# A scheduling edit around the seam between the gate/up products and the down products of a SwiGLU, on one NeuronCore

## The chip, the core and the metric

The kernel is one program on one core of a Trainium2 chip. The metric is the device time of one execution in microseconds (us), the median of several. Engines: PE is TensorE's matmul, PEld its weight load, ACT is ScalarE, DVE is VectorE, POOL is GpSimd, SP is the queue that issues most of the DMAs.

## The reference, cut to what matters

```python
def swiglu(x, w_gate, w_up, w_down):
    return (jax.nn.silu(x @ w_gate) * (x @ w_up)) @ w_down

x = x + 0.5 * swiglu(rmsnorm(x, ffn1_norm), ffn1_w_gate, ffn1_w_up, ffn1_w_down)
u = rmsnorm(x, mix_norm);  proj = u @ w_in          # then RG-LRU and SSD heads
x = x + concat([lru_out, ssd_out], -1) @ w_out
x = x + 0.5 * swiglu(rmsnorm(x, ffn2_norm), ffn2_w_gate, ffn2_w_up, ffn2_w_down)
```

There are 1,032 token columns (1,024 of a prompt and 8 of decoding), a model width of 1,024 and a hidden width of 2,816. All is float32. The edit touches only the two SwiGLU stages (called 1 and 2 here), which run the same code.

## The kernel before, in words

**Precision.** Each float32 product is made of three reduced ones: an operand is split into a high part (ACT copies it, rounded) and a low part (float32 minus high part, on POOL for weights and on DVE for tokens), and PE runs low weight x high token, high x high, high x low.

**Groups of seven products.** A SwiGLU is a sequence of `NGT` = 28 groups, q = 0 to 27. The first `NG` = 20 make gate and up; the last 8 make the down projection in two blocks of four (q = 20 to 23 and q = 24 to 27). Each group is a 2x2 block product by seven half-size products, always in the order p1, p2, p6, p5, p7, p3, p4 (`ORDER`), each of 24 matmuls (line 997). I number a product by o = 7q + n, n its place in that order: group 19 holds o = 133 to 139 and group 20 holds 140 to 146. A group's weight operands are four quarter blocks of two raw tiles (landed by DMA) and three sums of them, which DVE makes with four instructions in `weight_sums(f, q)` (lines 1800 to 1806). ACT makes the high part of operand o (`operand_high`, line 1339), POOL the low one (line 761, semaphore `op_ready`), in strict order of o, in a ring of six buffers: ACT takes operand o + 6 once product o is done.

**PSUM.** The seven products go to three two-bank areas, so PE waits for reads of them. In groups below 20 ACT copies p1, p6 and p5 out (`part`, line 1375) and DVE joins p2, p7 and p3 to the copies (`corners`, line 1825), then scales p4 (line 1845). p4 of such a group waits on PE for DVE's join of p7. In down groups DVE adds every product into the residual (line 1890), and on PE p6 waits for the read of p1, p7 for that of p6, p3 for that of p5, p4 for that of p7.

**Slots.** The tokens of the down groups are parts of the hidden array, which was stored to DRAM. They come back in `load_slot(f, o)` into 8 slots, numbered o = 0 to 13 (seven for each block). ACT makes the high part of a slot (`slot_high`, line 1381), DVE the low part (`slot_low`, line 1871). On PE, p1, p2, p6, ... of group 20 wait for `slot_low` of slots 0, 1, 2, ..., and group 24 for slots 7 to 13 likewise.

**Order.** Every engine has its instructions in one written order. On ACT, `slots_after` says after which product's step (in `group`) a slot is split. On DVE, `between` and `hooks` put work behind the read of a named product; in `corners` the hooks "p2", "p6" and "p5" all run right behind the join of p2, ahead of the join of p7. `weight_sums(f, q)` also waits until operand 7q - 2, the p3 of the group before, is split (line 1799), since it overwrites the three sum tiles that p6, p7 and p3 are split from. On SP, `down` issues weights (`down_weights`), slots, hidden stores and reloads of the residual (`x_again`).

After the 28 groups, six remaining hidden tiles (`PLAIN`) are multiplied plainly (line 867): DVE splits them in `hidden_low` (line 1875), and the first plain unit waits for tile after tile, each worth nine matmuls.

Of the kernel before, what the change touches and what calls it, by code (L numbers as in the profile page):

```python
# [17 lines left out]
KT = DM // P  # L18
# [19 lines left out]
NG = FT - 2  # L38
# [162 lines left out]
def build(nc, ins, outs):  # L201
# [13 lines left out]
    with ExitStack() as ctx:  # L215
# [42 lines left out]
        def result_tiles(f, q):  # L258
            return f.u if q % 2 else f.g[(q // 2 + 1) % 2]
# [214 lines left out]
        def sync(sp):  # L474
# [42 lines left out]
            def down_weights(f, src, q):  # L517
                b, side = divmod(q - NG, SIDES)
                group_weights(f, q, [src[2 * side + n, :, 8 * b * P:8 * (b + 1) * P] for n in range(2)])

            def store_hidden(f, i):
                sp.wait_ge(*f.h_ready.past(i + 1))
                for n in range(2):
                    sp.dma_start(d.hidden[:, 2 * i + n, :], f.u[n][:]).then_inc(f.h_stored.sem, 16)
                if 1 <= i <= MIXED:
                    sp.wait_ge(*f.h_mixed.past(i))
                    sp.dma_start(d.hidden_mix[:, i - 1], f.part).then_inc(f.mix_stored.sem, 16)
# [43 lines left out]
            def x_again(f, src, m):  # L571
                sp.dma_start(f.again[m], src[:, m, :]).then_inc(x_landed[m], 16)

            def down(f, x_src, src):
                tag = f.tag
                load_slot(f, 0)
                for m in range(2):
                    x_again(f, x_src, m)
                store_hidden(f, NG // 2 - 1)
                for m in range(2, 4):  # L580
                    x_again(f, x_src, m)
                down_weights(f, src, NG)
                for o in range(1, 5):
                    load_slot(f, o)
                down_weights(f, src, NG + 1)
                for o in range(5, SLOTS):
                    load_slot(f, o)
                down_weights(f, src, NG + 2)
                store_hidden(f, NG // 2)
                for m in range(4, 6):  # L590
                    x_again(f, x_src, m)
                sp.wait_ge(*f.h_stored.past(32 * (NG // 2 + 1)))
                for m in range(6, KT):
                    x_again(f, x_src, m)
                for q in range(NG + 3, NG + SIDES + 1):
                    down_weights(f, src, q)
                for o in range(SLOTS, 7 * BLOCKS):
                    load_slot(f, o)
                for q in range(NG + SIDES + 1, NGT):
                    down_weights(f, src, q)  # L600
                sp.wait_ge(*f.op_ready.past(NOPS))
                for m in range(2):
                    load(("d" + tag, m))
                for t in range(N_LAST):
                    load_hidden(f, t)
                for m in range(2, KT):
                    load(("d" + tag, m))
                    if tag == "1" and m >= 4:
                        keep(m - 4)
# [664 lines left out]
        def scalar(act):  # L1274
# [109 lines left out]
                act.wait_ge(*f.h_landed[t].past(16))  # L1384
                act.activation(f.hh[t][:], f.hr[t][:], ACT.Copy).then_inc(f.hid_hi.sem, 1)

            next_slot = 7 * (NG + SIDES - 1) + 1
            slots_after = {7 * (NG - 1) + n: o for o, n in enumerate((0, 1, 3, 4, 5, 6, 7, 14))}
            slots_after.update({next_slot + o - SLOTS: o for o in range(SLOTS, 7 * BLOCKS)})

            def group(f, q, extra=None):
# [339 lines left out]
        def vector(dve):  # L1731
# [76 lines left out]
            def scale(tile):  # L1808
                return dve.tensor_tensor(tile[:], tile[:], rstd[:], ALU.mult)
# [85 lines left out]
            def groups(f, extra):  # L1895
                def opening():
                    dve.wait_ge(*f.taken.past(4))
                    norm_ready(f)
                    scale(f.g[0][0])

                first = {"p2": opening, "p6": lambda: scale(f.g[0][1]).then_inc(f.scaled.sem, 1),
                         "p5": lambda: (scale(f.u[0]), scale(f.u[1])), "p7": lambda: product(f, 0, 0),
                         "p3": lambda: (product(f, 0, 1), weight_sums(f, 1))}
                def even(q):
                    def more():
                        if q // 2 <= MIXED:
                            hidden_mixes(f, q // 2)
                        if extra.get(q):
                            extra[q]()

                    return {"p2": lambda: product(f, q // 2, 0), "p6": lambda: product(f, q // 2, 1),
                            "p5": lambda: weight_sums(f, q + 1), "p7": more}

                def odd(q):
                    return {"p6": lambda: weight_sums(f, q + 1), "p5": extra.get(q)}

                for q in range(NG):
                    if q:
                        last_corner(f, q - 1)
                    between = first if q == 0 else odd(q) if q % 2 else even(q)  # L1920
                    if q == NG - 1:
                        between = {"p2": lambda: slot_low(f, 0), "p5": lambda: weight_sums(f, NG), "p7": lambda: slot_low(f, 1),
                                   "p3": lambda: slot_low(f, 2)}
                    corners(f, q, between)
                last_corner(f, NG - 1)
                slot_low(f, 3)

                def last_scale():
                    dve.drain()
                    scale(result_tiles(f, NG - 1)[0])  # L1930

                hooks = {NG: {"p1": lambda: slot_low(f, 4), "p2": lambda: slot_low(f, 5), "p6": lambda: slot_low(f, 6)},
                         NG + 1: {"p1": last_scale, "p2": lambda: end_corner(f, NG - 1), "p6": lambda: product(f, NG // 2, 0),
                                  "p5": lambda: product(f, NG // 2, 1)},
                         NG + 2: {"p6": lambda: slot_low(f, 7)},
                         NG + SIDES - 1: {"p6": lambda: slot_low(f, 8), "p5": lambda: slot_low(f, 9), "p4": lambda: slot_low(f, 10)},
                         NG + SIDES: {"p1": lambda: slot_low(f, 11), "p6": lambda: slot_low(f, 12), "p5": lambda: slot_low(f, 13)},
                         NGT - 1: {"p5": lambda: hidden_low(f, 0), "p7": lambda: hidden_low(f, 1),
                                   "p3": lambda: (hidden_low(f, 2), hidden_low(f, 3))}}
                for q in range(NG, NGT):  # L1940
                    between = dict(hooks.get(q, {}))
                    if q < NGT - 1:
                        between["p7"] = lambda q=q: weight_sums(f, q + 1)
                    down_group(f, q, between)
                for t in range(4, N_LAST):
                    hidden_low(f, t)

            def residual(f, m):
# [540 lines left out]
```

## Time and profile before

| what | us |
|---|---|
| median of 3 runs | 2097.86 (2097.81 to 2098.3) |
| the profiled execution, its own time | 2098.3 |
| its span | 2096.6 |
| PE busy | 2082.2 (99%) |
| DVE busy | 1473.5 (70%) |
| POOL busy | 950.2 (45%) |
| ACT busy | 865.9 (41%) |

The profiled execution's time is 1.7 us above its span, which is what lies around the span, and 0.44 us above the median. Stage 1's groups 0 to 27 run from 57.97 to 624.4 us of the span, stage 2's from 1451.27 to 2017.7 us.

### The profile page before, as it was taken

How to read it: one execution, taken by the hardware profiler on the slowest of the kernel's cores; microseconds unless marked ns; L12 is line 12 of the kernel's file. 1: busy time of each engine (PE TensorE's matmuls, PEld its weight loads, DVE VectorE, ACT ScalarE, POOL GpSimd, SP SyncE). 2: the span in 40 equal slices, each digit the busy share in tenths (PEclk: the TensorE clock that was granted, in tenths of full speed). 3: DMA queues.
4: the chain of work that ended last, by engine and by line, in shares of the span. 5: the costliest groups of instructions: out<-in, count | busy, mean ns of one | idle time of the engine just before them, and what ended most of it. 6: DMA issues, size and time to landing. Idle time of an engine off the chain costs nothing.

```text
span 2096.6 us, 37492 instructions
## 1 busy us (share of the span) xinstructions
PE 2082.2 (99%) x15762; PEld 2051.4 (98%) x15762; DVE 1473.5 (70%) x1361; ACT 865.9 (41%) x1288; POOL 950.2 (45%) x580
## 2 busy tenths in 40 slices
PE   9999999999999999999999999999999999999998
PEld 9999999999999999999999999999999999999998
DVE  7878667676644568878788596786766766675546
ACT  7433333352422235678786540124333333352324
POOL 4644445456643222352534552324544444464650
PEclk9999999999999999999999999999999999999999
DMA  5133232363523322310112422131223222456132
GB/s 174 62 122 122 82 121 102 142 223 122 182 84 106 115 81 101 123 54 32 54 43 75 149 81 94 48 125 61 108 95 109 110 106 88 176 182 226 58 122 81
DMA packets 83383, 227.48 MB, mean 109 GB/s; under 512 B 9608, under 2 KB 18312, under 8 KB 83216
## 3 DMA queue, kind: packets, MB, share of 16 engines
q1 hardware_dynamic: 82064, 224.56, 30.1%
q8 instruction: 125, 2.05, 0.4%
q10 hardware_dynamic: 1152, 0.52, 0.1%
q14 instruction: 42, 0.34, 0.1%
HBM read 162.05 MB, written 63.17 MB: 107 GB/s over the span
## 4 chain that ended last, share of the span: by engine, by line
PE 92%; DVE 3%; ACT 2%; DVEq 1%; issue 1%; DMA 0%; ACTq 0%; POOL 0%; SPq 0%; POOLq 0%
PE banks L997 54%; PE banks L867 28%; PE banks L911 3%; PE banks L1267 2%; PE banks L1178 0%; ACT gate_a L1543 0%; PE banks L1025 0%; PE banks L1032 0%; PE banks L1038 0%; PE banks L1174 0%; PE banks L1156 0%; ACT gate_x L1543 0%; PE banks L1148 0%; DVE decay L2213 0%; DVEq L2178 0%
## 5 line engine op out<-in xcount | busy, mean ns | idle before, releaser
L867 PE MATMUL banks<-u_hi,w_lo 128*128 128x344 f32 x864 | 285.8, 331 | 0.6 <-DVE lru_even L1748 0.3
L867 PE MATMUL banks<-u_hi,w_hi 128*128 128x344 f32 x864 | 275.9, 319 | 0.0
L867 PE MATMUL banks<-u_lo,w_hi 128*128 128x344 f32 x864 | 275.7, 319 | 0.0
L740 POOL TENSOR_TENSOR w_lo<-w_raw,w_hi 128x1024 fp32r<-128x1024 f32 (+1 forms) x68 | 167.1, 2457 | 166.4 <-DVE xbc L2184 123.6
L738 POOL TENSOR_SCALAR w_hi<-w_raw 128x1024 fp32r<-128x1024 f32 (+1 forms) x59 | 67.4, 1142 | 342.3 <-PE banks L867 274.6
L867 PEld LDWEIGHTS banks<-u_hi,w_lo 128*128 128x128 f32 x864 | 162.4, 188 | 7.4 <-issue 4.9
L867 PEld LDWEIGHTS banks<-u_hi,w_hi 128*128 128x128 f32 x864 | 162.4, 188 | 5.1 <-issue 4.3
L867 PEld LDWEIGHTS banks<-u_lo,w_hi 128*128 128x128 f32 x864 | 162.4, 188 | 0.0
L997 PE MATMUL banks<-mix_hi,w_lo 128*128 128x258 f32 x864 | 158.1, 283 | 0.0
L997 PE MATMUL banks<-mix_hi,w_hi 128*128 128x258 f32 x864 | 157.9, 283 | 0.0
L997 PE MATMUL banks<-mix_hi,w 128*128 128x258 f32 x832 | 151.5, 283 | 0.0
L997 PEld LDWEIGHTS banks<-mix_hi,w_lo 128*128 128x128 f32 x864 | 134.1, 190 | 0.0
L997 PEld LDWEIGHTS banks<-mix_hi,w_hi 128*128 128x128 f32 x864 | 133.8, 189 | 0.0
L1825 DVE TENSOR_TENSOR up<-banks,up 128x516 f32<-128x516 f32 x60 | 41.6, 694 | 128.6 <-PE banks L997 128.6
L761 POOL TENSOR_TENSOR w_lo<-w_sum,w_lo 128x512 fp32r<-128x512 f32 x58 | 82.9, 1430 | 105.1 <-ACT w_lo L1339 105.1
L761 POOL TENSOR_TENSOR w_hi<-w_sum,w_hi 128x512 fp32r<-128x512 f32 x56 | 78.1, 1395 | 112.1 <-ACT w_hi L1339 112.1
L997 PE MATMUL banks<-x_hi,w 128*128 128x258 f32 x704 | 128.7, 283 | 0.0
L997 PEld LDWEIGHTS banks<-mix_hi,w 128*128 128x128 f32 x832 | 128.6, 189 | 0.0
L761 POOL TENSOR_TENSOR w<-w_sum,w 128x512 fp32r<-128x512 f32 x54 | 80.0, 1483 | 101.1 <-ACT w L1339 100.9
L997 PE MATMUL banks<-mix_lo,w_lo 128*128 128x258 f32 x432 | 122.6, 284 | 0.0
L997 PE MATMUL banks<-mix_lo,w_hi 128*128 128x258 f32 x432 | 122.5, 283 | 0.0
L997 PE MATMUL banks<-mix_lo,w 128*128 128x258 f32 x416 | 117.7, 283 | 0.0
(374 smaller groups left out, 6677.3 us busy)
## 6 DMA issues: line engine op xcount, KB each, us to landing
w_raw<-in_gate_up SPq DMA_DIRECT2D x46, 512.0 KB, 4.1
hidden<-up SPq DMA_DIRECT2D x44, 516.0 KB, 3.6
raw<-in_gate_up SPq DMA_DIRECT2D x40, 512.0 KB, 4.1
w_raw<-in_w_in SPq DMA_DIRECT2D x36, 512.0 KB, 4.1
hidden_mix<-hidden_part SPq DMA_DIRECT2D x16, 1032.0 KB, 4.8
slot_raw<-hidden_mix SPq DMA_DIRECT2D x16, 1032.0 KB, 5.8
slot_raw<-hidden SPq DMA_DIRECT2D x12, 1032.0 KB, 6.8
raw<-in_down SPq DMA_DIRECT2D x16, 512.0 KB, 4.6
```

The lines of the kernel that those rows point to most:

```text
L738: pool.tensor_scalar(w_hi[s][:, 0:n], w_raw[s][:, 0:n], 1.0, 0.0, ALU.mult, ALU.add)
L740: pool.tensor_tensor(w_lo[s][:, 0:n], w_raw[s][:, 0:n], w_hi[s][:, 0:n].bitcast(F32), ALU.subtract).then_inc(split, 1)
L761: pool.tensor_tensor(to[:, 1, :], src, to[:, 0, :].bitcast(F32), ALU.subtract).then_inc(f.op_ready.sem, 1)
L867: end = pe.matmul(out[:, c, 0:CH], w[s][:, k * P:(k + 1) * P], x[kx][:, c * CH:(c + 1) * CH], start=(first and n == 0), stop=(last and n = ...
L911: end = pe.matmul(at[:, c, :], w[s][:, k * P:(k + 1) * P], x, start=(k == 0 and n == 0), stop=(k == KT - 1 and n == 2))
L997: end = pe.matmul(out[:, c, :], w[:, part, k * P:(k + 1) * P], x[:, cols], start=(opens and k == 0 and i == 0), stop=(k == 3 and i == 2), ...
L1267: end = pe.matmul(piece_bank(m, here), w[m][:, k * P:(k + 1) * P], x[k][:, here], start=(k == 0 and n == 0), stop=(k == n_last - 1 and n = ...
L1825: dve.tensor_tensor(halved(tile), bank, halved(tile), ALU.add).then_inc(f.ev.sem, 1)
```

## The change

It moves work on three engines, in both stages. On SP, the weights of group 20 are issued ahead of a hidden store and two `x_again`, the weights of group 21 ahead of slots 1 to 4, and `x_again` 4 and 5 go behind a wait for the stores. On ACT, the slots are split after later products: slot 0 after o = 136 and not 133, slot 1 after 137 and not 134, slots 2 to 6 two steps later than before, slot 7 four steps sooner (143, not 147), slots 8 to 13 two steps later. On DVE, `weight_sums(q + 1)` of the down groups goes from behind the read of p7 to behind that of p2 (behind p3 for q = 20 and 24), the scaling and products of the last hidden pair go from group 21 into group 20, some slots' low parts move by one or more reads, and only the first plain hidden tile is split ahead of the last group's p4.

```diff
@@ down(f, x_src, src), on SP
                 for m in range(2):
                     x_again(f, x_src, m)
+                down_weights(f, src, NG)
                 store_hidden(f, NG // 2 - 1)
                 for m in range(2, 4):
                     x_again(f, x_src, m)
-                down_weights(f, src, NG)
-                for o in range(1, 5):
-                    load_slot(f, o)
                 down_weights(f, src, NG + 1)
-                for o in range(5, SLOTS):
+                for o in range(1, SLOTS):
                     load_slot(f, o)
                 down_weights(f, src, NG + 2)
                 store_hidden(f, NG // 2)
-                for m in range(4, 6):
-                    x_again(f, x_src, m)
                 sp.wait_ge(*f.h_stored.past(32 * (NG // 2 + 1)))
-                for m in range(6, KT):
+                for m in range(4, KT):
                     x_again(f, x_src, m)
@@ scalar engine, ACT
-            next_slot = 7 * (NG + SIDES - 1) + 1
-            slots_after = {7 * (NG - 1) + n: o for o, n in enumerate((0, 1, 3, 4, 5, 6, 7, 14))}
+            first_slot, next_slot = 7 * (NG - 1) + 3, 7 * (NG + SIDES - 1) + 3
+            slots_after = {first_slot + n: n for n in range(SLOTS)}
             slots_after.update({next_slot + o - SLOTS: o for o in range(SLOTS, 7 * BLOCKS)})
@@ groups(f, extra), on DVE
                     if q == NG - 1:
-                        between = {"p2": lambda: slot_low(f, 0), "p5": lambda: weight_sums(f, NG), "p7": lambda: slot_low(f, 1),
+                        between = {"p2": lambda: slot_low(f, 0), "p6": lambda: weight_sums(f, NG), "p7": lambda: slot_low(f, 1),
                                    "p3": lambda: slot_low(f, 2)}
...
-                def last_scale():
+                def last_pair():
                     dve.drain()
                     scale(result_tiles(f, NG - 1)[0])
+                    end_corner(f, NG - 1)
-                hooks = {NG: {"p1": lambda: slot_low(f, 4), "p2": lambda: slot_low(f, 5), "p6": lambda: slot_low(f, 6)},
-                         NG + 1: {"p1": last_scale, "p2": lambda: end_corner(f, NG - 1), "p6": lambda: product(f, NG // 2, 0),
-                                  "p5": lambda: product(f, NG // 2, 1)},
-                         NG + 2: {"p6": lambda: slot_low(f, 7)},
-                         NG + SIDES - 1: {"p6": lambda: slot_low(f, 8), "p5": lambda: slot_low(f, 9), "p4": lambda: slot_low(f, 10)},
-                         NG + SIDES: {"p1": lambda: slot_low(f, 11), "p6": lambda: slot_low(f, 12), "p5": lambda: slot_low(f, 13)},
-                         NGT - 1: {"p5": lambda: hidden_low(f, 0), "p7": lambda: hidden_low(f, 1),
-                                   "p3": lambda: (hidden_low(f, 2), hidden_low(f, 3))}}
+                hooks = {NG: {"p1": lambda: slot_low(f, 4), "p2": lambda: slot_low(f, 5), "p6": lambda: slot_low(f, 6),
+                              "p5": last_pair, "p7": lambda: product(f, NG // 2, 0),
+                              "p3": lambda: (product(f, NG // 2, 1), weight_sums(f, NG + 1))},
+                         NG + 1: {"p7": lambda: slot_low(f, 7)},
+                         NG + SIDES - 1: {"p7": lambda: slot_low(f, 8), "p3": lambda: slot_low(f, 9),
+                                          "p4": lambda: slot_low(f, 10)},
+                         NG + SIDES: {"p1": lambda: slot_low(f, 11), "p6": lambda: slot_low(f, 12), "p5": lambda: slot_low(f, 13),
+                                      "p3": lambda: weight_sums(f, NG + SIDES + 1)},
+                         NGT - 1: {"p3": lambda: hidden_low(f, 0)}}
                 for q in range(NG, NGT):
                     between = dict(hooks.get(q, {}))
-                    if q < NGT - 1:
-                        between["p7"] = lambda q=q: weight_sums(f, q + 1)
+                    if q not in (NG, NG + SIDES, NGT - 1):
+                        between["p2"] = lambda q=q: weight_sums(f, q + 1)
                     down_group(f, q, between)
-                for t in range(4, N_LAST):
+                for t in range(1, N_LAST):
                     hidden_low(f, t)
```

## Rows read from the trace of the kernel before

**Rows 1.** The page, parts 1 and 2: span, PE, granted clock
```profile
span 2096.6 us, 37492 instructions
...
PE 2082.2 (99%) x15762; PEld 2051.4 (98%) x15762; DVE 1473.5 (70%) x1361; ACT 865.9 (41%) x1288; POOL 950.2 (45%) x580
...
PEclk9999999999999999999999999999999999999999
```

**Rows 2.** PE's waits over the whole span: total, times, longest
```profile
PE banks L1012 <- POOL later L725: 1.8, 1, 1.8
...
PE banks L997 <- issue: 1.6, 4, 0.6
```

**Rows 3.** The chain that ended last, stage 1: start, us, what, matmuls
```profile
57.97 415.36 PE banks L997 x3456
473.95 3.12 PE banks L997 x24
477.25 147.28 PE banks L997 x1224
```

**Rows 4.** PE in order of time: starts of p7, p3 and p4 of group 19
```profile
453.00 0.28 PE L997 MATMUL banks<-mix_hi,w_lo 128*128 128x258 f32 x1
...
455.89 0.28 PE L997 MATMUL banks<-x_hi,w 128*128 128x258 f32 x1
...
458.77 0.40 PE L997 MATMUL banks<-mix_hi,w 128*128 128x258 f32 x2
```

**Rows 5.** ACT in order of time, from the p5 step of group 19
```profile
453.20 0.60 ACT L1375 ACTIVATE up<-banks 128x516 f32<-128x516 f32 x1 [1.20 <-PE banks L997]
453.70 2.01 ACT L1407 ACTIVATE gate<-gate 128x1032 f32<-128x1032 f32 x2
...
456.13 1.92 ACT L1381 ACTIVATE slot_hi<-slot_raw 128x2064 fp32r<-128x2064 f32 x1
457.95 0.61 ACT L1339 ACTIVATE w_lo<-raw 128x512 fp32r<-128x512 f32 x1
```

**Rows 6.** DVE in order of time, groups 19 to 21
```profile
447.86 0.69 DVE L1825 TENSOR_TENSOR up<-banks,up 128x516 f32<-128x516 f32 x1 [3.63 <-PE banks L997]
448.48 2.30 DVE L1871 TENSOR_TENSOR slot_lo<-slot_raw,slot_hi 128x2064 fp32r<-128x2064 f32 x1
...
452.98 0.69 DVE L1806 TENSOR_TENSOR w_sum<-raw,w_sum 128x512 f32<-128x512 f32 x1
456.16 0.70 DVE L1825 TENSOR_TENSOR up<-banks,up 128x516 f32<-128x516 f32 x1 [2.49 <-PE banks L997]
456.78 2.99 DVE L1871 TENSOR_TENSOR slot_lo<-slot_raw,slot_hi 128x2064 fp32r<-128x2064 f32 x1
...
477.85 1.45 DVE L1800 TENSOR_TENSOR w_sum<-w_raw 128x512 f32<-128x512 f32 x1
...
482.62 1.48 DVE L1890 SCALAR_TENSOR_TENSOR x_again<-banks,x_again 128x516 f32<-128x516 f32 x2
...
487.11 2.39 DVE L1809 TENSOR_TENSOR up<-up,rstd 128x1032 f32<-128x1032 f32 x1
...
490.18 1.02 DVE L1853 TENSOR_TENSOR up<-up,rstd 128x516 f32<-128x516 f32 x1
...
495.76 1.23 DVE L1815 TENSOR_TENSOR up<-gate,up 128x1032 f32<-128x1032 f32 x1
```

**Rows 7.** POOL in order of time: low parts of operands
```profile
445.81 1.30 POOL L761 TENSOR_TENSOR w<-w_raw,w 128x512 fp32r<-128x512 f32 x1 [2.13 <-ACT w L1339]
...
464.23 3.35 POOL L761 TENSOR_TENSOR w<-raw,w 128x512 fp32r<-128x512 f32 x1
...
477.45 1.30 POOL L761 TENSOR_TENSOR w_lo<-w_raw,w_lo 128x512 fp32r<-128x512 f32 x1
```

**Rows 8.** SP's queue in order of time: the load of slot 1
```profile
444.55 0.38 SPq L544 DMA_DIRECT2D slot_raw<-hidden  x1
```

**Rows 9.** DVE, stage 1: group 22's p2 read; the plain tiles
```profile
509.34 0.70 DVE L1890 SCALAR_TENSOR_TENSOR x_again<-banks,x_again 128x516 f32<-128x516 f32 x1 [2.10 <-PE banks L997]
...
623.52 3.01 DVE L1875 TENSOR_TENSOR h_lo<-h_raw,h_hi 128x1032 fp32r<-128x1032 f32 x2
```

**Rows 10.** PE, stage 1: the first plain matmul
```profile
624.37 0.32 PE L867 MATMUL banks<-h_hi,w_lo 128*128 128x344 f32 x1
```

**Rows 11.** DVE, stage 2: the last two plain tiles
```profile
2019.94 3.79 DVE L1875 TENSOR_TENSOR h_lo<-h_raw,h_hi 128x1032 fp32r<-128x1032 f32 x2 [0.98 <-ACT h_hi L1385]
```

## The prediction

> **What bounds the kernel now.** I read the page first: PE is busy 2082.2 of 2096.6 us and its granted clock is full in all slices [rows 1]. Then PE's waits: the longest in the whole span is 1.8 us [rows 2]. The chain shows stage 1 as nearly unbroken matmuls: 1,224 take 147.28 us, so one is 0.1203 us and a product of 24 is 2.89 us. From 57.97, 415.36 us of work end at 473.33, but the next product starts at 473.95, and it ends at 477.07, before 477.25 [rows 3]. So the seam between group 19 and 21 costs 0.62 + 0.18 = 0.8 us. The view of waits has four such gaps under "issue", 1.6 us in all [rows 2]: two in each stage. If the edit removed both seams' stalls it would gain 1.6 us, 0.08%. That is under 0.2% (4.2 us, about what a measurement can tell from no change), so the question is only what new waits it makes.
>
> **ACT and DVE at group 19: the main cost.** I went through the three written orders step by step. ACT now splits slot 0 behind the p5 step, o = 136. That step opens when PE's p5 ends (p7 starts at 453.00 [rows 4]); ACT copies p5 at 453.20, does two Silu to 455.6 and one operand, and its next slot split runs at 456.13 for 1.92 us [rows 5]. This place was slot 2's and becomes slot 0's: its high part is done at 458.05, with 0.05 for the signal about 458.1. Nothing ahead of it falls away, since PE's p5 opens it.
>
> On DVE, slot_low 0 still stands behind the join of p2, which ends at 448.55 [rows 6], so DVE waits from there to 458.1. Queued behind it are weight_sums(20) and the join of p7 (the move of the sums from "p5" to "p6" changes nothing, as both run in one sequence). slot_low takes 2.30 alone and 2.99 beside POOL, the four sum instructions 2.9 (450.78 to 453.67), the join 0.7 [rows 6]. POOL has one operand in this stretch, so I take 2.7: 458.1 + 2.7 + 2.95 + 0.7 = 464.45. PE's p4 waits for that join and was due at 458.77 [rows 4]: **a stall of 5.7 us**. Bounds: 5.3 with slot_low at 2.30; 7.5 with 2.99 and sums slowed to 4.5 (below). Before, the join stood at 456.16 [rows 6] and p4 had 1.9 us to spare.
>
> **Group 20.** Everything on DVE is late and comes in one row: slot_low 1 (to 467.1), join p3 (467.7), slot_low 2 (470.4), scaling of p4 (471.1), slot_low 3 (it waits for ACT's slot 3, which stands behind the operand that PE's late p4 frees at 467.5: 471.1 to 473.8), read of p1 (474.6). PE does p4 464.45 to 467.3, p1 and p2 to 473.1, and p6 waits for the read of p1: 474.7, 1.6 lost. Then slot_low 4, read p2, slot_low 5, read p6 end at 481.3, where p7 was due at 480.5: 0.9. slot_low 6 and read p5 end at 484.7 against 484.3: 0.5. Then the moved last pair's scaling delays the read of p7: the two instructions (2.4 and 0.7; beside POOL they were 2.39 and 1.02 [rows 6]) and the read take 3.9, so p4 starts at 488.7 and not 487.7: 1.0. **Together 4.0**, bounds 2 and 6 with slot_low at 2.30 or 2.99 (six of them). POOL's low parts, 3.35 each beside slot_lows [rows 7], stay a product or more ahead: the one for p3, the last of three that ACT gives out at 467.5 to 469.2, is done at 478.1, needed at 484.8.
>
> **Group 21.** The two products of the last pair and weight_sums(21) now stand behind the reads of p7 and p3 of group 20: read p7 488.6, product (1.23 in its shorter case [rows 6]) 489.9, read 490.7, product 491.9, sums 494.9. ACT then makes the high part of p6, and next in its order is slot 7 (1.9 us), then p5, p7, p3. POOL's low part of p3 is done at 501.7 (four low parts at 1.3 [rows 7], behind ACT). p6 itself is in time. But weight_sums(22) stands behind the read of p2 (498.3) and waits for that low part of p3, as it overwrites the sums. Behind it queues the read of p6, which PE's p7 needs at 503.1. The sums start at 501.75, beside POOL's next operands. In the trace four such instructions took 477.85 to 482.62, 4.8 us, beside POOL at 477.45 [rows 6, 7], against 2.95 alone. I take 5.2, as three operands wait on POOL and not two: read p6 done at 507.7, **a stall of 4.6, taken as 4.5**. Bounds: 2.5 with sums at 2.95, 5.5 above.
>
> **Groups 22 to 27.** In steady groups the sums behind p2's read begin at the start of POOL's operand for p1 (p2's end frees its buffer). In group 22 they would begin at 509.95, behind the read at 509.34 [rows 9]. With 2.95 + 0.7 + 0.7 (to the end of p6's read) they leave 0.9 to spare before p7; one operand of POOL beside them costs about that. I put 0.3 for all such groups. In group 25 the sums wait again, since weight_sums(25) is behind p3's read of group 24, late after slot_low 11 to 13: low part of p3 at 570.7, sums 4.8, read: 576.2, against p7 due at 575.4: 0.9. **Together 1.2**, bounds 0 and 3. The second block's slots: slot_low 8 to 13 end at 541.5 to 559.5, each 2 us or more before its product, and the reads between them just in time: nothing.
>
> **SP.** Group 20's weights go out earlier; nothing waits for them. Group 21's wait for operand 139, done at 447.1 [rows 7], and slot 1 is issued behind them at about 448 and not 444.55 [rows 8]. ACT now takes slot 1 after slot 0 and operand 141, at 458.5, so 10 us hide the transfer; slots 2 to 7 go out as their products end. `x_again` 4 to 7 go out after the last store, about 497, for group 22 at 519. Cost nothing; without this cover a slot's transfer would add its own lateness to the DVE row above.
>
> **The end.** hidden_low 1 to 5 now stand behind the last read (about 625.3). The first plain unit starts at 624.37 [rows 10] and needs tile 1 nine matmuls (1.4 us) later, at 625.8. Two hidden_low took 3.01 in stage 1 [rows 9] and 3.79 in stage 2 [rows 11]: 1.5 to 1.9 each, where PE needs one per 1.4. Stage 1: tile 1 at 627.1, 1.3 late, then 0.1: **1.4**. Stage 2: 1.4, then 0.1 to 0.4 for further tiles: **2.0**. Bounds 0.8 and 3.
>
> **The sum.** Stage 1: 5.7 + 4.0 + 4.5 + 1.2 + 1.4 - 0.8 (old stalls, included in the new walk) = 16.0. Stage 2, whose seam has the same distances: 16.6. PE is the bound behind both stages, so all of it goes through: 2098.3 + 32.6 = 2130.9 for a profiled execution; the median shown is 0.44 lower: 2130.5.
>
> **Rivals.**
> *The later waits don't form* (chance 0.17): DVE's and POOL's instructions are a little faster than I took, or the ACT backlog clears, and weight_sums(22) and (26) don't hold a read. For it: PE's p6 ends at 500.3 and its read is needed only at 503.1, so 2.8 us of lateness are free. Against: the wait on operand p3 is written in the code, and the sums come behind two moved products. Without 4.5 and 0.9 a stage: 32.6 - 10.8 = 21.8, 2119.7.
> *Group 20 absorbs its row* (0.11): PE's stall gives DVE time to catch up. Against: what DVE does next waits for PE's p4 or ACT. Without 4.0 a stage: 2122.5.
> *The clock falls* (0.18): PE has had no wait over 1.8 us and full clock [rows 1, 2]; it would now have 5.7 and 4.5. At 1.2 GHz and not 2.4, a matmul of 0.12 us could take 0.24, so each product done at that level costs up to 2.9. Some of it is hidden, as DVE is the bound in group 20. One product lost per long stall in part, four stalls: +4 to +12; middle 2138.5. The Trainium skill, "TensorE: Matmul & The Clock Gate", section "Part 1: The HAM clock gate (the 'warmup' mystery)", says that an idle TensorE is put at 1.2 GHz and must be kept busy to return; no wait in this trace is long enough to show it.
> *Not slower* (0.04): the join of p7 is not held, because ACT has slot 0's high part by 452.4 (458.77 less 0.1, 0.7, 2.95, 2.7), the point from which it decides. Then only the old stalls go: 2098.3 - 1.6 - 0.4 = 2096.3. Against it: ACT's p5 copy starts only at 453.20 [rows 5].
>
> **How the numbers follow.** The forecast as summed has 0.50. The range 2114 to 2144 covers it with its bounds (all lower ones together are 9.8 a stage, 2117.9; all upper ones 24.2, 2146.7; they will not all fall on one side, so its own range is 2120 to 2142), the lower halves of the two smaller cases, and most of the clock's. Faster by over 0.2%: 0.01; within: 0.04; slower: 0.95.
>
> **What would show it.** In the changed profile: DVE idle from 448.6 to about 458 ahead of slot_low 0, released by ACT slot_hi; p4 of group 19 starting near 464.5; PE gaps of 1 to 2 before p6, p7, p3, p4 of group 20; one of about 4.5 before p7 of group 21, with DVE's sums behind POOL; one of about 1.3 after the first nine plain matmuls; PE's clock full. I am wrong if p4 of group 19 starts at 458.8, or if DVE's sums in group 21 start right behind the read of p2.

## The result and the profile after

The changed kernel takes 2148.1 us (median of 4 runs, 2147.78 to 2149.4) against 2097.87 us: a ratio of 1.0241, 95% interval 1.0223 to 1.0257. It is slower, by 50.2 us. I had forecast 2130.5 and a range of 2114 to 2144; the time lies 4 us above the range.

The profiled execution took 2150.97 us with a span of 2149.2, so it is 2.9 us above the median; its span is 52.6 us longer than that of before. First the page of the changed kernel, to be held against [rows 1] (part 1 busy times, part 2 the granted clock by slice).

```profile
span 2149.2 us, 37492 instructions
...
PE 2099.4 (98%) x15762; PEld 2064.2 (96%) x15762; DVE 1488.9 (69%) x1361; ACT 868.2 (40%) x1288; POOL 950.5 (44%) x580
...
PEclk9999999999999999999999999999999999989999
```

The same instructions ran. PE is busy 17.2 us longer, for the same matmuls: that is the first sign that not all of the loss is waiting. The clock row gives only a hint of it, a single 8 for the slice from 1880.6 to 1934.3 us. PE's waits over the whole span, which had been 1.6 us in total in the two SwiGLU stages [rows 2]:

```profile
PE banks L993 <- DVE up L1821: 12.1, 2, 6.1
PE banks L993 <- DVE x_pair L1886: 8.8, 5, 4.9
PE banks L993 <- DVE x_again L1886: 8.7, 5, 4.8
PE banks L863 <- DVE h_lo L1871: 4.6, 5, 1.1
PE banks L993 <- DVE slot_lo L1867: 3.8, 2, 2.0
```

They sum to 38.0 us, 36.4 more than before. Stage 1 in order of time shows where (in brackets: the idle time ahead, and what ended it); the line numbers are lower by 4 than before.

```profile
465.15 0.80 PE L993 MATMUL banks<-mix_hi,w 128*128 128x258 f32 x2 [6.08 <-DVE up L1821]
...
469.61 0.40 PE L993 MATMUL banks<-slot_hi,w_hi 128*128 128x258 f32 x2
...
477.37 0.47 PE L993 MATMUL banks<-slot_hi,w 128*128 128x258 f32 x2 [1.83 <-DVE slot_lo L1867]
...
509.94 0.58 PE L993 MATMUL banks<-slot_hi,w_lo 128*128 128x258 f32 x1 [4.84 <-DVE x_again L1886]
...
532.32 0.51 PE L993 MATMUL banks<-slot_hi,w_hi 128*128 128x258 f32 x2 [0.64 <-DVE x_again L1886]
...
553.39 0.51 PE L993 MATMUL banks<-slot_hi,w_lo 128*128 128x258 f32 x2 [0.63 <-DVE x_again L1886]
...
595.96 0.50 PE L993 MATMUL banks<-slot_hi,w 128*128 128x258 f32 x2 [1.99 <-DVE x_again L1886]
...
617.01 0.50 PE L993 MATMUL banks<-slot_hi,w_hi 128*128 128x258 f32 x2 [0.57 <-DVE x_again L1886]
...
648.18 0.42 PE L863 MATMUL banks<-h_hi,w_lo 128*128 128x344 f32 x1 [0.64 <-DVE h_lo L1871]
...
650.97 0.42 PE L863 MATMUL banks<-h_hi,w_lo 128*128 128x344 f32 x1 [1.10 <-DVE h_lo L1871]
```

In this order they are p4 of group 19 (it had started at 458.77 [rows 4]), the start of group 20 without a wait, p6 of group 20, p7 of groups 21, 22, 23, 25 and 26, and two places in the first plain unit (the unit had started at 624.37 [rows 10]). Stage 2 has the same waits in the same places, and a third one, of 1.10, in the plain unit.

DVE at the seam, to be held against [rows 6]: behind the join of p2 it stands idle for 9.52 us until ACT's high part of slot 0, then come slot_low 0, the four sums and the join of p7. Further on, slot_low 3 waits for ACT's high part of slot 3, and the read of p1 of group 20 stands behind it; it ends at 477.26, just ahead of PE's p6 at 477.37. So that wait is one for the read of p1, though the view of waits puts it down to slot_lo.

```profile
448.00 0.70 DVE L1821 TENSOR_TENSOR up<-banks,up 128x516 f32<-128x516 f32 x1 [3.63 <-PE banks L993]
458.21 2.31 DVE L1867 TENSOR_TENSOR slot_lo<-slot_raw,slot_hi 128x2064 fp32r<-128x2064 f32 x1 [9.52 <-ACT slot_hi L1377]
460.44 1.75 DVE L1796 TENSOR_TENSOR w_sum<-raw,raw 128x512 f32<-128x512 f32 x1
...
463.80 0.69 DVE L1802 TENSOR_TENSOR w_sum<-raw,w_sum 128x512 f32<-128x512 f32 x1
464.41 0.69 DVE L1821 TENSOR_TENSOR up<-banks,up 128x516 f32<-128x516 f32 x1
...
473.33 3.15 DVE L1867 TENSOR_TENSOR slot_lo<-slot_raw,slot_hi 128x2064 fp32r<-128x2064 f32 x1 [2.11 <-ACT slot_hi L1377]
476.57 0.69 DVE L1886 SCALAR_TENSOR_TENSOR x_again<-banks,x_again 128x516 f32<-128x516 f32 x1
```

Now the part that the waits don't explain. p4 of group 19 lasts from 465.15 to 469.61, 4.46 us for a product of 2.89. The view of windows gives PE's granted clock in the stretches behind the waits (columns: stretch, its length and PE busy, PEld, DVE, ACT, POOL, then PEclk as a share of 2.4 GHz, DMA):

```profile
465.00:471.00 6.00, 5.85 (x36) 5.85 (x37) 6.00 (x5) 3.23 (x5) 3.64 (x2) 0.71 0.70 243
477.30:483.00 5.70, 5.63 (x34) 5.66 (x35) 5.61 (x3) 1.94 (x3) 4.13 (x3) 0.70 0.54 184
509.90:516.00 6.10, 6.06 (x39) 6.07 (x40) 2.20 (x3) 0.63 (x1) 2.14 (x2) 0.75 0.01 3
1882.00:1888.00 6.00, 5.92 (x38) 5.92 (x39) 6.00 (x5) 3.40 (x5) 3.88 (x2) 0.75 0.52 180
1894.20:1900.00 5.80, 5.73 (x35) 5.76 (x36) 5.70 (x3) 1.66 (x3) 3.98 (x3) 0.71 0.55 184
1927.00:1934.00 7.00, 6.95 (x36) 6.95 (x37) 2.01 (x3) 0.63 (x1) 1.95 (x2) 0.58 0.00 0
2014.30:2020.00 5.70, 5.66 (x34) 5.66 (x35) 1.39 (x2) 0.63 (x1) 1.54 (x2) 0.70 0.01 3
```

A mean of 0.71 over 6 us means that about 58% of it was at the lower level of 1.2 GHz, and half of that time is lost: (1 - 0.71) x 6 = 1.74 us. The seven stretches add up so to 12.8 us. 36.4 of waits and 12.8 of slow products are 49.2 of the 52.6 us. The rest goes with the waits: each makes the following work later by more than its idle time. In group 22, for one, p3 starts 6.68 us behind p5, where before it was 5.76: 0.92 more for a wait of 0.64. At about 0.28 each, 15 more waits than before are some 4 us (an estimate).

The starts of products give the loss stage by stage, with all of that in it. The last column is a kernel described below (fill), in which PE's clock is full up to group 25. Each number is the time in us from the start of group 19 to the start of the product, if nothing else is said.

| start of | before | changed | fill |
|---|---|---|---|
| stage 1: p4 of group 19 | 17.28 | 23.52 | 23.56 |
| stage 1: group 21 | 41.60 | 51.74 | 50.28 |
| stage 1: group 22 | 61.82 | 78.37 | 75.81 |
| stage 1: p4 of group 27 | 179.99 | 201.43 | 200.38 |
| stage 2: p4 of group 19 | 17.36 | 23.57 | 23.63 |
| stage 2: group 21 | 41.68 | 51.95 | 50.36 |
| stage 2: group 22 | 61.83 | 79.84 | 75.91 |
| stage 2: p4 of group 27 | 179.96 | 204.44 | 200.59 |
| stage 2's group 19, from p4 of group 27 of stage 1 | 1213.21 | 1215.45 | 1215.47 |
| the end of the span, from p4 of group 27 of stage 2 | 81.91 | 86.28 | 86.26 |

The changed kernel is later by 21.4, 24.5, 2.2 and 4.4 us in the four parts, together 52.5.

### The profile page after: what moved, and what is told of

It reads as the page before. It is cut to its first block, busy times and chain, and to the rows that moved or that the text cites. A ratio compares the mean times of both kernels' runs of the same rounds, so it can differ in the third digit from the quotient of the medians.

```text
span 2149.2 us, 37492 instructions
## 1 busy us (share of the span) xinstructions
PE 2099.4 (98%) x15762; PEld 2064.2 (96%) x15762; DVE 1488.9 (69%) x1361; ACT 868.2 (40%) x1288; POOL 950.5 (44%) x580
## 4 chain that ended last, share of the span: by engine, by line
PE 84%; DVE 8%; ACT 3%; DVEq 2%; issue 1%; POOL 1%; DMA 0%; ACTq 0%; SPq 0%; POOLq 0%
PE banks L993 47%; PE banks L863 26%; PE banks L907 3%; PE banks L1263 2%; DVEq L1797 1%; DVE w_sum L1802 1%; ACT slot_hi L1377 1%; DVE w_sum L1800 1%; DVE h_lo L1871 1%; DVE slot_lo L1867 1%; DVE raw L1798 1%; DVE w_raw L1798 0%; PE banks L1174 0%; ACT gate_a L1539 0%; DVE w_sum L1796 0%
## 5 line engine op out<-in xcount | busy, mean ns | idle before, releaser
L993 PE MATMUL banks<-slot_hi,w_lo 128*128 128x258 f32 x608 | 115.1, 289 | 11.1 <-DVE x_pair L1886 5.6
```

What stands on the lines that cost most here:

```text
L993: end = pe.matmul(out[:, c, :], w[:, part, k * P:(k + 1) * P], x[:, cols], start=(opens and k == 0 and i == 0), stop=(k == 3 and i == 2), ...
```

## The experiments

Each ran beside the kernel before on its own chip. The changed kernel stands at 1.0241.

**act_back.** ACT's order alone as before.

```diff
-            first_slot, next_slot = 7 * (NG - 1) + 3, 7 * (NG + SIDES - 1) + 3
-            slots_after = {first_slot + n: n for n in range(SLOTS)}
+            next_slot = 7 * (NG + SIDES - 1) + 1
+            slots_after = {7 * (NG - 1) + n: o for o, n in enumerate((0, 1, 3, 4, 5, 6, 7, 14))}
```

> The changed kernel with ACT's slot order of before alone (slots 0, 1 behind o = 133, 134 and so on). My theory (a chain on DVE that starts with the wait for slot 0): the 6.2 us wait ahead of p4 of group 19, the slow product behind it, the 2.0 us wait ahead of p6 of group 20 and the slow products behind that go, about 11 us a stage; the sums behind p2 keep their cost (3 to 5 us in group 21, 5 in the later groups), and so does the end. Expected 2120 to 2130 us. Rival (the ACT move is only a part, DVE's new order alone holds p4 as well): still 2140 or more. Rival (the ACT move is everything): 2098 to 2102.

Measured: 2142.63 us, 1.021 (1.0195 to 1.0225). It is above the range; the number is that of the first rival, but its reason is not: p4 of group 19 no longer waits for DVE. Now p7 of group 19 waits for ACT's copies, 5.92 us in stage 1 and 4.14 in stage 2. ACT's waits in the seam of stage 1 say why:

```profile
ACT slot_hi L1377 <- DMA slot_raw<-hidden: 9.1, 1, 9.1
```

ACT wants slot 1 early, and SP's new order issues its load behind the weights of group 21, at 448.64 us and not 444.55 [rows 8]; ACT's copies of p6 and p5 queue behind it. So SP's edit costs nothing only under ACT's new order.

**act_sp_back.** ACT's and SP's order as before (the two parts of the diff undone): DVE's part alone.

> The changed kernel with ACT's slot order and SP's order of before: DVE's part of the edit alone. With ACT's order alone put back, slot 1's load, issued behind group 21's weights, landed at 456.1 and held ACT's copies of p6 and p5. Theory now (ACT's and SP's move are a pair, each costs 5 to 6 us a stage by its own wait): with both back no wait is left ahead of group 20's p6, and the time is 2098 plus group 21 (about 4 with the slow product), groups 22 to 26 (4.9) and the end (2.3 and 4.4) in each stage: 2120 to 2127 us. Rival (SP's move costs nothing, as I predicted): 2142 as with ACT's order alone.

Measured: 2130.9 us, 1.0151 (1.0137 to 1.0165), so 4 us above the range, but the structure is as expected: the waits of group 19 and of p6 in group 20 are gone, those of before (0.62 ahead of p7 of group 20, 0.15 ahead of p3) are back, a new one of 0.81 stands ahead of p4 of group 20, and p7 of group 21 waits 4.12. The pair of ACT's and SP's edits is worth 17 to 19 us of the 50 (by the medians and by the ratios), DVE's part the other 31 to 33.

**sp_back.** SP's order alone as before.

> The changed kernel with SP's order of before alone. Theory: under ACT's late order SP's move is hidden, the wait ahead of p4 of group 19 stays at 6.1 us: 2147 to 2149 us. Rival (SP's order is late for something else too): under 2145.

Measured: 2151.51 us, 1.0252 (1.0238 to 1.0266), not distinguishable from 1.0241. The wait ahead of p4 of group 19 is 6.08, the same. Under ACT's late order SP's move costs nothing.

**join_first.** Slot 0's low part goes behind the join of p7.

```diff
-                        between = {"p2": lambda: slot_low(f, 0), "p6": lambda: weight_sums(f, NG), "p7": lambda: slot_low(f, 1),
+                        between = {"p6": lambda: weight_sums(f, NG), "p7": lambda: (slot_low(f, 0), slot_low(f, 1)),
```

> The changed kernel with slot 0's low part behind DVE's join of p7 of group 19 and not ahead of it. ACT and SP as changed. Theory (p4 of group 19 waits only because the join is queued behind slot_low 0): p4 starts on time, near 458.9 us; the next wait, ahead of p6 of group 20, grows to about 4 us, since the read of p1 stands behind slot_low 3; p6 of group 20 starts near 471 and not 477: 2134 to 2140 us. Rival (the lateness only moves to the next wait): 2146 or more, with p6 of group 20 near 477.

Measured: 2141.06 us, 1.0204 (1.0188 to 1.022). PE's waits show none for the join any more and two of 3.7 ahead of p6 of group 20, where there had been 6.1 and 1.8 to 2.0:

```profile
PE banks L993 <- DVE x_pair L1886: 8.9, 5, 5.0
PE banks L993 <- DVE x_again L1886: 8.8, 5, 5.0
PE banks L993 <- DVE slot_lo L1867: 7.3, 2, 3.7
```

p6 of group 20 starts at 470.68, where 471 was expected. The queue behind slot_low 0 is thus shown as the cause of the 6.1. The total fell by 7 us and not 8 to 14: the longer wait ahead of p6 takes back a part of the 12 us, p3 of group 20 waits 0.80, and the clock falls behind the 3.7 as well.

**sums_p7.** Sums of groups 22, 23, 26 and 27 behind p7, as before.

```diff
-                    if q not in (NG, NG + SIDES, NGT - 1):
+                    if q == NG + SIDES - 1:
                         between["p2"] = lambda q=q: weight_sums(f, q + 1)
+                    elif q not in (NG, NG + SIDES, NGT - 1):
+                        slot = between.get("p7")
+                        between["p7"] = lambda q=q, slot=slot: (weight_sums(f, q + 1), slot and slot())
```

> The changed kernel with weight_sums of groups 22, 23, 26 and 27 behind the read of p7 and not p2 (those of 24 stay behind p2). My theory: the wait of 4.8 us ahead of p7 of group 21 with the slow product behind it, and the waits of 0.6 to 2 us in groups 22, 25 and 26 go: about 10.5 us in stage 1 and 13 in stage 2, so 2124.5 us (2121 to 2129). Rival (these waits are DVE's lateness from group 20, and would stay in another place): 2140 or more. p4 of group 19 keeps its wait of about 6 us under both.

Measured: 2127.16 us, 1.0136 (1.0121 to 1.0151): 20.9 us less, inside the range. The wait of 6.1 for the join stays, those ahead of p7 in groups 21, 22, 25 and 26 are gone. The one of 0.63 in group 23 stays, as the sums of group 24 are still behind p2.

**only_sums.** The kernel before with those sums, and those of group 24, behind p2.

```diff
-                    if q < NGT - 1:
+                    if q in (NG, NG + SIDES):
                         between["p7"] = lambda q=q: weight_sums(f, q + 1)
+                    elif q < NGT - 1:
+                        rest = between.get("p2")
+                        between["p2"] = lambda q=q, rest=rest: (weight_sums(f, q + 1), rest and rest())
```

> The kernel before with weight_sums of groups 22, 23, 24, 26 and 27 behind the read of p2 and not p7; all else as before. Theory (sums there run beside two operands of POOL, take 4.9 us and hold the read of p6, which PE's p7 needs): waits of 0.6 or more ahead of p7 in groups 21, 22, 23 and 26 and about 2 in group 25, some 6 us a stage with what they cost behind them: 2107 to 2113 us. Rival (they came only with the late start of the changed kernel): 2099 to 2101.

Measured: 2116.36 us, 1.0084 (1.0067 to 1.0101): 17 us more than before from this one move, 3 above the range, so these waits don't need the late start of the changed kernel. They don't lie as expected, though. p7 of group 21 waits 1.98 us (stage 2: 2.09), that of 22 0.64 (2.43), that of 25 0.61 and not 2, that of 26 0.57; in group 23 p3 and p4 wait, 0.37 and 0.19. DVE in group 21 of this kernel (the read of p2, then the four sums) shows the sums at 4.9 us:

```profile
489.13 0.69 DVE L1890 SCALAR_TENSOR_TENSOR x_again<-banks,x_again 128x516 f32<-128x516 f32 x1
489.74 1.02 DVE L1800 TENSOR_TENSOR w_sum<-raw,raw 128x512 f32<-128x512 f32 x1
490.83 1.63 DVE L1802 SCALAR_TENSOR_TENSOR raw<-raw 128x512 f32<-128x512 f32 x1
492.53 1.64 DVE L1804 SCALAR_TENSOR_TENSOR w_sum<-raw,raw 128x512 f32<-128x512 f32 x1
494.25 0.69 DVE L1806 TENSOR_TENSOR w_sum<-raw,w_sum 128x512 f32<-128x512 f32 x1
```

Behind the 1.98 the clock is 0.68 from 496 to 501 us. Behind the 2.09 and the 2.43 of stage 2 it stays at 1.00.

**sums_short.** One of the four sums left out in groups 22 to 27; the output is then not the reference's, and only the time is of use.

```diff
-                dve.scalar_tensor_tensor(f.s[0][:], a21, -1.0, a11, ALU.mult, ALU.subtract)
-                dve.drain()
-                dve.tensor_tensor(f.s[2][:], a12, f.s[0][:], ALU.subtract).then_inc(f.sums_ready.sem, 1)
+                end = dve.scalar_tensor_tensor(f.s[0][:], a21, -1.0, a11, ALU.mult, ALU.subtract)
+                if q < NG + 2:
+                    dve.drain()
+                    end = dve.tensor_tensor(f.s[2][:], a12, f.s[0][:], ALU.subtract)
+                end.then_inc(f.sums_ready.sem, 1)
```

> The changed kernel with one of the four sum instructions of DVE left out in groups 22 to 27 (the sum for p3, so the hidden-to-output products of those groups are not the reference's). Theory (the length of the sums, with what POOL adds, holds the read of p6): each gets 0.8 to 1.7 us shorter, so the waits of 0.6 in groups 22, 23 and 26 vanish, 2.0 in group 25 and 4.8 in group 21 lose 0.8 or more: 4 to 6 us less, 2142 to 2144 us. Rival (these waits are the wait for operand p3, not the length): 2148.

Measured: 2142.06 us, 1.0207 (1.0192 to 1.0222): 6.0 less. The waits of 0.6 in groups 22, 23 and 26 are gone, 1.99 in group 25 is 0.53, 4.84 in group 21 is 4.06. So the length of the sums holds the read of p6 in the steady groups; most of group 21's wait has another source.

**slot7_late.** ACT's split of slot 7 later.

```diff
-            slots_after = {first_slot + n: n for n in range(SLOTS)}
+            slots_after = {first_slot + n: n for n in range(SLOTS - 1)}
+            slots_after[7 * NG + 7] = SLOTS - 1
```

> The changed kernel with ACT's split of slot 7 behind o = 147, as before, and not behind 143. Theory (it stands between ACT's operands of group 21 and delays the low part for which weight_sums(22) waits): the wait ahead of p7 of group 21 falls from 4.8 to about 3.8 us in each stage, 2145 to 2147 us. Rival (POOL alone paces it): 4.8 as before, 2148.

Measured: 2148.53 us, 1.0235 (1.022 to 1.0251). The wait falls as expected, from 4.84 to 3.87 (stage 2: 4.93 to 3.88), but the time does not by an amount that can be told apart: it is the rival's number with the theory's mechanism. A likely reason, not shown, is that the slow products vary from execution to execution by more than the microsecond.

**end_back.** The plain tiles' low parts where they were (p5: 0, p7: 1, p3: 2 and 3; the loop from 4).

> The changed kernel with the plain hidden tiles' low parts where they were before (tile 0 behind p5 of the last group, 1 behind p7, 2 and 3 behind p3). My theory: the waits among the first plain matmuls go, 2.3 us in stage 1 and 4.4 in stage 2: 2141.5 us (2140 to 2143). Rival (POOL's weight splits hold those matmuls, not DVE's order): no difference, 2148. Rival (the wait moves ahead of p4 of the last group): 2145 to 2148.

Measured: 2144.51 us, 1.022 (1.0204 to 1.0235), 3.6 less by the medians; the waits for h_lo are gone altogether. 6.6 was expected. By the starts, the plain units' part is 2.2 us in stage 1 and 4.4 in stage 2, of which 1.7 and 2.9 are idle time; in the trace of end_back the 81.91 us of before are back, and its span is 6.7 us below the changed kernel's. The medians show less of it, and where the difference lies is open.

**rest.** All three larger parts undone: ACT and SP as before, the sums as in sums_p7, the end as in end_back.

> The changed kernel with ACT's and SP's order of before, the sums of groups 22, 23, 26 and 27 behind p7, and the plain tiles where they were: what is left is the last pair and weight_sums(21) in group 20, weight_sums(24) behind p2, weight_sums(25) and slots 7 to 10 a read or so later. Theory: 0.8 in the seam as before, another 0.8 ahead of p4 of group 20, 0.7 in group 23: 2 to 4 us above the kernel before, 2100 to 2102 us. Rival (a part of the loss sits in what is left): over 2104.

Measured: 2100.88 us, 1.0009 (1.0 to 1.0019), within the range. The last pair's move into group 20 and the later slots cost a wait of 0.8 us a stage ahead of p4 of group 20; the 0.7 expected in group 23 didn't come.

**fill.** Work for PE inside the three longest waits of a stage.

```diff
+                fills = {(NG - 1, "p4"): (40, twos[0], main_read(NG - 2)), (NG, "p6"): (12, twos[3], main_read(NG - 1)),
+                         (NG + 1, "p7"): (36, twos[0], main_read(NG))}
...
+                    if (q, name) in fills:
+                        count, to_bank, read = fills[q, name]
+                        pe.wait_ge(*f.op_ready.past(o + 1))
+                        pe.wait_ge(*f.ev.past(read))
+                        hi = tokens[name](0)[0]
+                        for n in range(count):
+                            pe.matmul(to_bank[:, n % 2, :], w[:, 0, 0:P], hi[:, 0:QT], start=True, stop=True,
+                                      skip_group_check=True)
```

> The changed kernel with work for PE in its three longest waits of each stage: 40 idle matmuls ahead of p4 of group 19, 12 ahead of p6 of group 20, 36 ahead of p7 of group 21, written to a bank pair that is read out already and that the next user clears; nothing that is kept changes. They are shorter than the waits. Theory (the granted clock falls in long waits and the slow products behind them cost time): clock 0.99 goes up to 1.00 in all but the waits of group 25, products behind the waits take 2.9 us and not 4.4 to 5.3, and the time falls by 5 to 8 us, to 2140 to 2143. Rival (slow products cost nothing as DVE is the bound there): 2147 to 2149 with the clock up. Rival (idle work delays the product behind it): over 2149.

Measured: 2144.95 us, 1.022 (1.0203 to 1.0237), 3.2 less where 5 to 8 were expected. Behind the filled waits the clock is full; behind the unfilled one of group 25 it now fell in stage 1 too, where it had not in the changed kernel:

```profile
464.70:470.70 6.00, 5.96 (x49) 5.97 (x50) 6.00 (x4) 4.70 (x6) 5.23 (x2) 1.00 0.93 323
...
508.20:514.20 6.00, 5.97 (x49) 5.97 (x50) 3.41 (x3) 0.63 (x1) 3.35 (x2) 1.00 0.01 3
592.90:598.90 6.00, 5.96 (x37) 5.97 (x38) 1.39 (x2) 0.64 (x1) 1.83 (x2) 0.72 0.00 0
```

That slow products cost time is shown, and that they cost less than they are slow by: at full clock the wait of 0.64 ahead of p7 of group 20 came back, which they had covered, as DVE was late there anyway. By the table, full clock up to the start of group 22 is worth 78.37 - 75.81 = 2.6 us in stage 1 and 79.84 - 75.91 = 3.9 in stage 2, where the slow products came to 5.0 and 6.1. Behind p7 of group 25 nothing covers them: from there to group 26 it is 10.28 us in stage 2 of the changed kernel, with the slow stretch, and 8.75 in stage 1, without it, so 1.5. The clock's net price in the profiled execution is therefore about 8 us of the 52.6, and not 12.8.

**early_low.** From the kernel before, not the changed one: slot 1's low part goes into DVE's idle time between the sums and the join of p7 (from 453.67 to 456.16 [rows 6]), slots 2 and 3 one place earlier.

```diff
-                        between = {"p2": lambda: slot_low(f, 0), "p5": lambda: weight_sums(f, NG), "p7": lambda: slot_low(f, 1),
-                                   "p3": lambda: slot_low(f, 2)}
+                        between = {"p2": lambda: slot_low(f, 0), "p5": lambda: (weight_sums(f, NG), slot_low(f, 1)),
+                                   "p7": lambda: slot_low(f, 2), "p3": lambda: slot_low(f, 3)}
...
                 last_corner(f, NG - 1)
-                slot_low(f, 3)
```

> The kernel before with the low part of slot 1 behind weight_sums(20), in DVE's idle 2.5 us ahead of the join of p7, and slots 2 and 3 one place earlier each. Theory: the two old waits of a stage (0.62 ahead of p7 of group 20, 0.17 ahead of p3) go, as the reads behind the slots come about 1 us sooner: 1.6 us less than before, ratio 0.9992 to 0.9995. Rival (they move, p4 of group 19 or p6 of group 20 waits): 1.000 or above.

Measured: 2096.86 us, 0.9988 (0.9979 to 0.9997), over 11 runs. All four waits of [rows 2] under "issue" are gone, and the read of p6 of group 20 starts at 471.48 where the trace of before had it behind a low part that ended at 473.06. By the medians it is 1.7 us faster than the kernel before. By the traces the groups of each stage are shorter by 1.26 and 1.28 us (p4 of group 27 starts 178.73 and 178.68 us behind group 19), so the two stalls of a stage had cost 1.3 and not 0.8.

In so small a difference one more thing counts. The runs of the kernel before lie in two bunches, near 2097.9 and near 2099.5, and so do those of early_low (2095.4 and 2096.9) and rest (2100.1 and 2101.6). In the trace of rest, from the upper bunch, the clock falls once between the stages, among 8x8 matmuls and 1.7 us behind a wait of 0.31, and the stretch between the stages is 1.6 us longer than in the traces of before and early_low, both from the lower bunch, which have no such fall:

```profile
767.00:771.00 4.00, 4.00 (x39) 3.98 (x37) 2.52 (x4) 2.63 (x3) 0.00 (x0) 0.57 0.63 194
```

That this one fall parts the bunches is likely, and not shown for runs without a trace. Bunch by bunch, early_low is 2.5 us faster than the kernel before, as its trace has it.

## Why the prediction missed: point by point

**Confirmed, with its size: p4 of group 19.** Forecast 5.7 from the queue behind slot_low 0; measured 6.08 and 6.05. Two smaller errors in it go against each other: slot_low took 2.31 and not 2.7, the four sums 4.05 (460.44 to 464.49, the first 1.75 beside POOL) and not 2.95. join_first shows the cause.

**Group 20, forecast 4.0.** The first of its waits, 1.6 ahead of p6, measured 1.83 and 1.96, for the reason given (the read of p1 behind slot_low 3). The other three (0.9, 0.5, 1.0) didn't appear. Slow products hid only a part of them: at full clock, in fill, they are 0.64, 0.18 and none. So the term was too large, 2.4 us a stage by the starts in fill (50.28 - 23.56, less 41.60 - 17.28) against 4.0 less the old 0.8. In act_sp_back the last of the three shows as 0.81.

**Group 21, forecast 4.5.** Measured 4.84 and 4.93: the sums start at 503.30 behind the wait for operand p3 and take 5.8. By the starts in fill the group cost 5.3 and 5.4. slot7_late shows ACT's share of it, 1.0.

**Groups 22 to 27, forecast 1.2: mis-sized.** Measured 3.8 of waits in stage 1 (0.64, 0.63, 1.99, 0.57) and 4.9 by the starts, four times the forecast. I had let one operand of POOL overlap the sums and put 0.3 for all steady groups and 0.9 for group 25. In the trace of group 22 two overlap (POOL from 526.68 to 528.46 and from 529.56), the four instructions take 4.8 and not 4, and each such group loses 0.9.

```profile
526.64 0.68 DVE L1796 TENSOR_TENSOR w_sum<-w_raw 128x512 f32<-128x512 f32 x1
527.39 1.62 DVE L1798 SCALAR_TENSOR_TENSOR w_raw<-w_raw 128x512 f32<-128x512 f32 x1
529.09 0.69 DVE L1800 SCALAR_TENSOR_TENSOR w_sum<-w_raw 128x512 f32<-128x512 f32 x1
529.85 1.62 DVE L1802 TENSOR_TENSOR w_sum<-w_raw,w_sum 128x512 f32<-128x512 f32 x1
```

**The end, forecast 1.4 and 2.0: mis-sized.** Measured 1.7 and 2.9 in waits, 2.2 and 4.4 by the starts. The old seam was mis-sized too: it cost 1.3 us a stage (early_low), and not 0.8.

**SP, forecast nothing.** It holds in the changed kernel (sp_back), but not by itself: with ACT's order of before it costs waits of 5.9 and 4.1 us (act_back).

**Two steps failed: the small terms of the sum, and the clock that it took as full.** The terms first. By the starts at full clock the loss is 6.3 + 2.4 + 5.3 + 4.9 + 2.2 = 21.1 us in stage 1, where I had summed 16.0, and 6.3 + 2.4 + 5.4 + 4.9 + 4.4 = 23.4 in stage 2, where I had 16.6 (for groups 22 to 27 and the end these are the starts of the changed kernel, less the 1.5 of its slow stretch): 44.5 and not 32.6. Most of the missing 12 us are groups 22 to 27 (7.4) and the end (3.2). In idle time alone this hardly shows, 36.4 against 32.6. That these are close is partly luck: group 20's term was too large where that of groups 22 to 27 was too small, and I had counted no loss around a wait.

Then the clock. The sum put it at nothing; it cost about 8 us net in the profiled execution. It was the rival "the clock falls", to which I gave 0.18 and +4 to +12, and its size fits. Its condition was too narrow, a fall behind the four long stalls only, while it fell behind seven waits, three of them of 1.8 to 2.0 us. Without the clock the forecast would have been 2130.5 + 11.9 = 2142.4 us, at the upper edge of the range; with it the time is above. Neither error alone leads out of the range. The profiled execution is 2.9 us above the median, so the clock's part in the median may be smaller than 8.

The Trainium skill, "TensorE: Matmul & The Clock Gate", section "What's actually happening", describes the throttled clock as the default, released by activity. This trace agrees in the fall (0.71 behind the 6.08).

The rival in which group 20 absorbs its row is refuted: group 20 costs 2.4 us a stage at full clock, and 3.9 in stage 1 of the changed kernel. That the later waits don't form and that it isn't slower are refuted by the waits of 4.84 and 6.08.

What stays open: how much of the clock's price is in the median, why the medians of end_back and slot7_late show less than their traces, and why the clock falls behind one wait of about 2 us and not behind the next. Filling group 25's waits too wasn't tried.

## What to carry to other kernels

Where an engine with its work in one written order waits for a late input, price not that input but what is queued behind it: here a low part that PE needed at 461 stood ahead of a join that PE needed at 458.8. An order on one engine (SP) can be free only under another engine's order, so pairs are tested as pairs. And when the bound engine is TensorE at full clock, a wait can cost more than its length: about 0.3 us for any of them here, and behind seven of the eight waits of 1.8 us and up of the changed kernel also 1.5 to 2.9 us of slow products, of which a part is free where the next product would have waited anyway. Small waits that come back in every group add up: those of groups 22 to 27 cost nearly 10 us here, about as much as the clock.

## What the runs showed of the hardware

In the SwiGLU stages the granted clock fell to its lower level, 1.2 GHz, behind waits of only 1.8 to 2.0 us, in some places in one execution and not in another: behind the 1.99 ahead of p7 of group 25 not in stage 1 of the changed kernel, but in its stage 2 (0.70) and in both stages of fill (0.72). Behind waits of 2.09 and 2.43 us in only_sums it did not fall, nor behind those of 0.6 us in the groups. A wait is not all that counts: in five of the traces (rest, only_sums, end_back, sums_short, act_sp_back) it also fell once between the stages, 1.7 to 3.4 us behind a wait of 0.3, with a row of 8x8 matmuls in between.

DVE's sum instructions of 128 x 512 take 0.69 us alone and 1.60 to 1.75 us while POOL subtracts, and POOL's 1.30 becomes up to 3.35 beside DVE's longer low parts [rows 7]. The Trainium skill, "GPSIMD Engine Reference", section "8. Key points", names the shared interfaces as a source of contention for DVE instructions with two inputs in SBUF; the traces agree with it.
